# Output weights split in the attention drains, two tiles' rows loaded there, dense blocks multiplied first

## The edit

The output phase's weights, their high and low parts and the two row buffers get fixed places that outlive the attention phase. In layer 0's drain ScalarE makes the high parts of quarters 1, 2 and 3 and VectorE the low part of quarter 1; in layer 1's drain ScalarE makes all four high parts and VectorE the low parts of quarters 0, 1 and 2. The numbers in the lists are steps after the last projection: the last attention output belongs to step 4. The rows of the first two tiles are loaded in the drain. In layer 0 the output phase turns blocks 2 to 7 of tile 0 first and multiplies quarters 1, 2, 3 and then 0, where quarter 0 holds the merged columns; its identity products go from twice 14 calls to 6 calls. The two clears of the router's lists move to step 3.

```diff
@@ sync engine, attention phase
+                    if w_out is not None and e[1] == total - 4:
+                        sp.wait_ge(projected, 2 * total)
+                        for n in range(2):
+                            if not raw_out:
+                                p = total - NT + PT + n
+                                sp.wait_ge(stored[p % OR], 16 * (p // OR + 1))
+                            for rows, c in w_out["parts"]:
+                                t = ORDER[n]
+                                sp.dma_start(ring["out_rows"][:, n, c:c + rows.shape[1]], rows[t * P:(t + 1) * P])\
+                                  .then_inc(w_out["rows_in"][n], 16)
@@ scalar engine, attention phase
-                            for q, arrived in enumerate(w_out["loaded"]):
-                                act.dma_start(ring["w_out"][:, q], w_out["w"][q]).then_inc(arrived, 16)
+                            for q in w_out["sequence"]:
+                                act.dma_start(ring["w_out"][:, q], w_out["w"][q]).then_inc(w_out["loaded"][q], 16)
+                if e[0] == "OH":
+                    act.wait_ge(w_out["loaded"][e[1]], 16)
+                    act.copy(oh[:, e[1] * KW:(e[1] + 1) * KW, :], ring["w_out"][:, e[1]]).then_inc(out_high, 1)
@@ vector engine, attention phase
+                if e[0] == "OL":
+                    dve.wait_ge(out_high, split_high.index(e[1]) + 1)
+                    ks = slice(e[1] * KW, (e[1] + 1) * KW)
+                    dve.tensor_tensor(ol[:, ks, :], ring["w_out"][:, e[1]], oh[:, ks, :].bitcast(F32), ALU.subtract)
@@ scalar engine, output phase
-            w_high(0)
-            w_high(1)
+            if ME:
+                act.wait_ge(front_turned, 1)
+                act.copy(oTh[:, 0, KA:KD], ps_t[:, KA:KD, :]).then_inc(front_high, 1)
+            for q in late_high:
+                w_high(q)
...
-                if s == 1:
-                    w_high(2)
-                    w_high(3)
@@ vector engine, output phase
-            dve.memset(aff, 0.0).then_inc(cleared, 1)
-            dve.memset(best, 0.0).then_inc(cleared, 1)
...
-            w_low(0)
+            if ME:
+                w_low(late_low[0])
+                front_low_part()
+                w_low(late_low[1])
             for s in range(STEPS):
+                if s == 3:
+                    lists_cleared()
...
+                    ks = slice(0, KA if n == 0 and ME else KD)
+                    dve.tensor_tensor(oTl[:, n % 2, ks], ps_t[:, ks, :], oTh[:, n % 2, ks].bitcast(F32), ALU.subtract)\
+                       .then_inc(ol_out, 1)
+                    if n == 0:
+                        for q in late_low if not ME else ():
+                            w_low(q)
...
-                if s == 0:
-                    w_low(1)
-                if s == 1:
-                    w_low(2)
-                    w_low(3)
+                if s == 0 and ME:
+                    for q in late_low[2:]:
+                        w_low(q)
@@ tensor engine, output phase
-            def multiply(n, part):
+            def multiply(n, part, begin=0, end=WQ - 1):
                 b = n % 2
+                if n == 0 and ME and part == begin:
+                    pe.wait_ge(front_low, 1)
                 if part == 0:
                     pe.wait_ge(ol_out, n + 1)
...
+                if n == 0 and part in late_low:
+                    pe.wait_ge(w_split, late_low.index(part) + 1)
...
-            keep_busy(pe, idle_bank, ident, 14 if ME else 7)
+            if ME:
+                turn_o(0, range(KA, KD), front_turned)
+                keep_busy(pe, idle_bank, ident, 6)
+                multiply(0, 1, 1, 0)
+                multiply(0, 2, 1, 0)
+                turn_o(0, range(KA))
+                multiply(0, 3, 1, 0)
             for s in range(STEPS):
                 for n in at_step(s, 1):
-                    turn_o(n)
-                    if n == 0:
-                        keep_busy(pe, idle_bank, ident, 14 if ME else 7)
+                    if n or not ME:
+                        turn_o(n)
+                    if n == 0 and not ME:
+                        keep_busy(pe, idle_bank, ident, 7)
                 for n in at_step(s, 2):
-                    multiply(n, 0)
+                    if n or not ME:
+                        multiply(n, 0)
+                    else:
+                        multiply(0, 0, 1, 0)
@@ encoder
+        ab_out = out_weights(a["w_out_ab"], "ab_out", "ab_rows", [(ob, A_OUT)], (1, 2, 3, 0),
+                             [(3, "OH", 1), (4, "OH", 2), (4, "OH", 3), (4, "OL", 1)])
+        c_out = out_weights(a["w_out_c"], "c_out", "c_rows", [(oc, 0)], (0, 1, 2, 3),
+                            [(2, "OH", 0), (2, "OL", 0), (3, "OH", 1), (3, "OL", 1), (4, "OH", 2), (4, "OH", 3), (4, "OL", 2)])
```

More of the change, by code:

```diff
@@ L224, with __init__ @@
 class Work:
-    def __init__(self, steps, turns, fresh, have, follows):
-        self.have, self.follows = have, follows
+    def __init__(self, steps, turns, fresh, have, follows, split_out=()):
+        self.have, self.follows, self.split_out = have, follows, split_out
         self.kinds = [st["kind"] for st in steps for _ in range(turns)]
@@ L309, in banded_order @@
                 events.append(("V", g))
+            events += [(kind, q) for at, kind, q in self.split_out if at == p - self.total]
         return events
@@ L444, in attention_phase @@
     skip = WQ if split else 0
-    work = Work(steps, turns, fresh, skip, follow is not None)
+    work = Work(steps, turns, fresh, skip, follow is not None, w_out["split"] if w_out else ())
     units, groups, events, batch0 = work.units, work.groups, work.events, work.batch0
@@ L450, in attention_phase @@
     own = N * WQ
+    oh, ol = ring["out_high"], ring["out_low"]
     gn = ph.sb("gn", [P, KD])
@@ L504, in attention_phase @@
     half_ready, tally = ph.sem("half_ready"), ph.sem("tally")
+    out_high = ph.sem("out_high")
     mask_in, roots_stored, roots_in = ph.sem("mask_in"), ph.sem("roots_stored"), ph.sem("roots_in")
@@ L918, in _ @@
             tile, stage = -1, 3
+            split_high = [e[1] for e in events if e[0] == "OH"]
             def tile_up_to(x):
@@ L1100, in choose, with output_phase @@
         chain.link(dve.match_replace(aff[rows, :], best[rows, e8], aff[rows, :], -1.0))
-def output_phase(nc, state, o_parts, arec, x_rows, gain, gain_col, w_router, ring, loaded, y_rows, h_rows, lists):
+def output_phase(nc, state, o_parts, arec, x_rows, gain, gain_col, w_router, ring, w_out, y_rows, h_rows, lists):
     ph = Phase(nc, state)
@@ L1111, in output_phase @@
     KW = KD // WQ
[L1112 to L1115, removed]
+    ph.sb("room", [P, 3 * KD * D + 2 * D])
+    wraw, ident, wh, wl, ob = ring["w_out"], ring["ident"], ring["out_high"], ring["out_low"], ring["out_rows"]
+    loaded, rows_in, sequence = w_out["loaded"], w_out["rows_in"], w_out["sequence"]
+    late_high = [q for q in sequence if q not in [x for _, kind, x in w_out["split"] if kind == "OH"]]
+    late_low = [q for q in sequence if q not in [x for _, kind, x in w_out["split"] if kind == "OL"]]
     wr, wg, gc = ph.sb("wr", [P, KD, NE]), ph.sb("wg", [P, KD, NE]), ph.sb("gc", [P, KD])
@@ L1118, in output_phase @@
     half = ph.sb("half", [P, 1])
-    ob = ph.sb("ob", [P, 2, D])
     xb = ph.sb("xb", [P, 2, D])
@@ L1156, in output_phase, with o_count @@
     OIN = len(o_parts) + ME
+    KA = A_OUT // P if ME else 0
+    front_turned, front_high, front_low = ph.sem("front_turned"), ph.sem("front_high"), ph.sem("front_low")
+    def o_count(n):
+        return 16 * (ME + OIN * (n // 2))
     STEPS = NT + 5
@@ L1181, in load_o @@
                                  arec.rearrange("s (t p) c -> t p s c", p=P)[ORDER[n]]).then_inc(o_in[b], 16)
-                for rows, c in o_parts:
+                for rows, c in o_parts if n >= 2 else ():
                     sp.dma_start(ob[:, b, c:c + rows.shape[1]], tiles(rows)[ORDER[n]]).then_inc(o_in[b], 16)
@@ L1244, in _ @@
                         act.wait_ge(multiplied, n - 1)
-                    act.copy(oTh[:, n % 2], ps_t[:, :, :]).then_inc(oh_out, 1)
+                    if n == 0 and ME:
+                        act.copy(oTh[:, 0, 0:KA], ps_t[:, 0:KA, :]).then_inc(oh_out, 1)
+                    else:
+                        act.copy(oTh[:, n % 2], ps_t[:, :, :]).then_inc(oh_out, 1)
                 for n in at_step(s, 3):
@@ L1276, in merge_start @@
                 b = n % 2
-                dve.wait_ge(o_in[b], OIN * 16 * (n // 2 + 1))
+                dve.wait_ge(o_in[b], o_count(n))
                 nb = rec[:, b, :, :, HD].rearrange("p s j -> p j s")
@@ L1296, in w_low @@
                 ks = slice(q * KW, (q + 1) * KW)
-                dve.wait_ge(high_w, q + 1)
+                if q in late_high:
+                    dve.wait_ge(high_w, late_high.index(q) + 1)
                 dve.tensor_tensor(wl[:, ks, :], wraw[:, q], wh[:, ks, :].bitcast(F32), ALU.subtract).then_inc(w_split, 1)
```

(76 more changed lines are left out.)

## The program it belongs to

```
def mixer_ab(h, w_in, ..., w_out):
    ...
    wgt = jax.nn.softmax(jnp.stack(lses, axis=0), axis=0)
    oa = jnp.einsum('gblh,gblhd->blhd', wgt, jnp.stack(outs, axis=0)).reshape(b, l, A_OUT)
    ...
    return jnp.concatenate([oa, ob], axis=-1) @ w_out

def encode(x, ...):
    for layer in range(DEPTH):
        h = rms_norm(x, norm_mix[layer])
        x = x + (mixer_ab(h, ...) if layer % 2 == 0 else mixer_c(h, ...))
        h = rms_norm(x, norm_ffn[layer])
        x = x + expert_choice_moe(h, w_router[layer], w_gate[layer], w_up[layer], w_down[layer])
    return x
```

## The kernel as it stood

| what | us |
|---|---|
| median of three runs | 3955.05 (3954.21 to 3955.1) |
| profiled execution: its own time | 3954.68 |
| profiled execution: span | 3952.9 |
| TensorE products, busy | 3809.3 (96%) |
| VectorE busy | 2642.7 (67%) |
| ScalarE busy | 2098.0 (53%) |
| layer 0: first instructions of the output phase | 1177.4 |
| layer 0: first product with output weights | 1193.44 |
| layer 0: first residual sum (`yb`) starts | 1204.9 |
| layer 1: first instructions of the output phase | 2813.6 |
| layer 1: first product with output weights | 2822.11 |
| layer 1: first residual sum starts | 2833.59 |

### Profiler output for the unedited kernel

How to read it: one execution, slowest core, us unless ns; L and a number is a source line. 1 busy time by engine, 2 the same in 40 slices (tenths; PEclk the granted TensorE clock), 3 DMA queues, 4 the chain that set the end, 5 groups by cost and what they waited for, 6 DMA issues and landing times. The chain is left out here.

```text
span 3952.9 us, 70851 instructions
## 1 busy us (share of the span) xinstructions
PE 3809.3 (96%) x25008; PEld 3578.8 (91%) x25008; DVE 2642.7 (67%) x5353; ACT 2098.0 (53%) x3836; POOL 855.7 (22%) x1367
## 2 busy tenths in 40 slices
PE   8999999999989989999999999999997999999998
PEld 8989989999988779999999989999886999999998
DVE  6565665676665577777777757777536777777775
ACT  6554554555542245655565546555323556655664
POOL 5132230333330011111111133332000111111112
PEclk9999999999999989999999999999998999999999
DMA  3000001122124378877887731000335788778874
GB/s 110 9 22 7 24 17 36 43 71 62 51 87 152 121 247 251 270 245 239 253 267 246 245 102 50 32 23 16 138 139 191 231 252 268 246 239 252 270 242 139
DMA packets 492026, 583.97 MB, mean 148 GB/s; under 512 B 21536, under 2 KB 447520, under 8 KB 491808
## 3 DMA queue, kind: packets, MB, share of 16 engines
q1 hardware_dynamic: 473952, 522.44, 40.9%
q0 software_dynamic: 15680, 50.34, 5.5%
q10 hardware_dynamic: 2176, 8.39, 0.5%
HBM read 514.89 MB, written 66.22 MB: 147 GB/s over the span
## 5 line engine op out<-in xcount | busy, mean ns | idle before, releaser
L1711 DVE TENSOR_TENSOR wl<-raw,wh 128x2048 fp32r<-128x2048 f32 x384 | 876.2, 2290 | 193.6 <-ACT wh L1654 157.6
L1654 ACT CAST wh<-raw 128x2048 fp32r<-128x2048 f32 x384 | 730.6, 1910 | 24.1 <-DMA raw<-in_w_gate 21.9
L1827 PE MATMUL ps_g<-xT,wh 128*128 128x384 f32 x2048 | 593.5, 356 | 0.5 <-DVE xT L1717 0.5
L1827 PE MATMUL ps_u<-xT,wh 128*128 128x384 f32 x2048 | 593.5, 356 | 0.0
L1829 PE MATMUL ps_u<-xT,wl 128*128 128x192 f32 x2048 | 477.3, 253 | 0.0
L1829 PE MATMUL ps_g<-xT,wl 128*128 128x192 f32 x2048 | 477.3, 253 | 0.0
L151 PE MATMUL psP<-ring_high,hTh 128*128 128x384 f32 (+1 forms) x1344 | 461.0, 343 | 12.0 <-DVE ring_low L810 5.7
L153 PE MATMUL psP<-ring_high,hTl 128*128 128x384 f32 (+1 forms) x1344 | 442.3, 329 | 0.0
L152 PE MATMUL psP<-ring_low,hTh 128*128 128x384 f32 (+1 forms) x1344 | 442.1, 329 | 0.0
L1059 PEld LDWEIGHTS psO<-V,pT 128*128 128x128 f32 x3456 | 418.5, 193 | 20.2 <-issue 10.3
L1059 PE MATMUL psO<-V,pT 128*128 128x64 f32 x3456 | 416.7, 273 | 4.8 <-ACT pT L746 3.1
(11 more groups left out here) (214 smaller groups left out, 7732.7 us busy)
## 6 DMA issues: line engine op xcount, KB each, us to landing
raw<-in_w_gate SPq DMA_DIRECT2D x128, 1024.0 KB, 6.5
raw<-in_w_up SPq DMA_DIRECT2D x128, 1024.0 KB, 6.4
raw<-in_w_down SPq DMA_DIRECT2D x128, 1024.0 KB, 7.2
xb<-in_x SPq DMA_DIRECT2D x72, 256.0 KB, 2.8
out_y<-yb SPq DMA_DIRECT2D x24, 512.0 KB, 2.6
h_rows<-hb SPq DMA_DIRECT2D x24, 512.0 KB, 2.9
ring_raw<-in_w_a SPq DMA_DIRECT2D x24, 384.0 KB, 3.9
xb<-in_x SPq DMA_DIRECT2D x12, 512.0 KB, 4.5
```

Source lines behind the costliest of these rows:

```text
L1654: act.copy(wh[:, j % SPL], raw[:, j % RAW]).then_inc(w_high, 1)
L1711: dve.tensor_tensor(wl[:, j % SPL], raw[:, j % RAW], wh[:, j % SPL].bitcast(F32), ALU.subtract)\
L1827: both = lambda **fl: pe.matmul(ps[:, f, 0:2 * CAP], wh[:, j % SPL, k, fs], xT[:, k].rearrange("p h c -> p (h c)"), **fl)
```

## Timing with the edit

New time over old: 0.9979, so close to no change.

The kernel takes 3948.31 us (median of twelve runs, 3942.86 to 3953.29) against 3955.79 us before (twelve runs, 3954.21 to 3958.95): ratio 0.9979, interval 0.997 to 0.9988. The gain of 7.5 us is clear of the noise and just under 0.2%.

What follows compares the result with a forecast made beforehand. Almost the whole span was taken as TensorE work, with VectorE becoming the limit in layer 0's output phase. Sum: 3955.05 - 6.5 + 0.7 - 2.0 + 2.0 = 3949.3 us, range 3945.5 to 3953.5.

Steps and rivals of the forecast that it cites:

- layer 0's dense blocks: Layer 0's output phase: tile 0's six dense blocks are multiplied while the merge runs; tile 1's products start 6.5 us earlier.
- Tile 0's products were to end 8.1 us sooner: Layer 0's output phase: tile 0's products end near 1196.5 instead of 1204.6.
- VectorE as the new limit: Layer 0, before tile 2 is turned: VectorE has three merges (about 3.5 us), three quarters, and tiles 0 and 1's low parts.
- Layer 0's drain: After the last attention output: cast (1.90) and low part (2.29) end about level with the last store; 0.7 us lost with row loads.
- The strongest rival: Both drains: row loads queue ahead of attention stores, VectorE's outputs wait; with delayed low parts over 8 us lost, 3957 us.
- Layer 1's output phase: Start of layer 1's output phase: turning waited for the rows; with them there early, products begin some 2 us sooner.
- Layer 1's drain, the step that missed: Layer 1's drain: quarter 0's low part (2.29 us) precedes a copy in VectorE's queue; 1.7 us charged, 0.3 at the end.
- layer 1 comes out even: Layer 1 as a whole: 2.0 us gained by early rows against 2.0 us lost in the drain.

## Review

### Why the prediction was right, and where a step of it missed

The forecast was 3949.3 us, within 0.2% of before; the kernel took 3948.31 against 3955.79. The sum had four terms.

**The main cause: layer 0's dense blocks.** The prediction said that the six dense blocks of tile 0 are multiplied while the attention groups are merged, so that tile 1's products start 6.5 us sooner. They started 22.8 us into the output phase instead of 28.9: 6.1 us. With the rest of the change kept, but tile 0 multiplied only as a whole behind its merge, the kernel took 3956.57 us, as long as before (ratio 1.0001, 0.9992 to 1.0011), and tile 1's products started 28.6 us in; with layer 1's part of the change alone it took 3956.61 us. With the change in layer 0 alone it took 3949.72 us (ratio 0.9981). The gain is therefore these products moved under the merges; splitting weights and loading rows in the drain belongs to it and brings next to nothing by itself in layer 0 (3956.57 against 3956.61 us). Two sizes on the way were off. Tile 0's products were to end 8.1 us sooner; the first residual sum started 21.5 instead of 27.5 us into the phase, 6.0 us sooner. And the sum carried the 6.5 us through to the end, while the turning of the first residual sum gained only 4.5 us: behind TensorE's waits the clock was low for 3.4 us in tile 1's products. In the four profiles with the dense blocks first this gain was 3.7 to 5.0 us, and the whole phase up to the first gather of expert rows took 218.2 to 221.0 us, against 224.0 to 226.5 in the four without.

**VectorE as the new limit.** Forecast from its queue: low parts of 2.29 us and merges of about 3.5 us. TensorE indeed waited 2.40 us for the merge of tile 1 and 2.33 us for that of tile 2. That is why the 13 us by which the first product moved forward became 6 at tile 1.

**Layer 0's drain.** Charged with 0.7 us; it took 18.8 us from the weight loads to the next phase instead of 18.3: 0.5 us. The strongest rival, that the loads of two tiles' rows hold up the attention stores, did not come: VectorE's last three outputs in layer 0's drain started 1.74 and 2.07 us apart after the change, and 1.74 and 2.06 us apart before (the one wait for a store took 1.84 and 1.70 us), and in layer 1's drain no output waited for a store. The prediction also said that with fewer identity products the first products may run at the low clock but wait for merges anyway. Both halves showed. In the profile of the full change the clock was high when the phase began; in two of the four profiles with this order it stayed low until 4.6 and 5.0 us into the phase, the first six turnings took 1.51 us instead of 0.85, and tile 1's products started 22.9 and 22.8 us in all the same, since TensorE then waited 1.84 and 1.57 us for the merge of tile 1 instead of 2.40.

**Layer 1's output phase.** The gain was put at 2 us and measured 3.2 us (first product 5.3 instead of 8.5 us in). Rows that are there early were half of the mechanism. The prediction read the start of the turning as a wait for the rows, but before the change TensorE ran seven identity calls for 3.32 us there and waited only 0.17 us behind them. The change also drops these calls, which had been overlooked; by these rows the early rows alone would have brought 0.17 us in such an execution (an estimate). Of the 3.2 us, 2.1 were left at the first gather of expert rows (211.8 us instead of 213.9).

**Layer 1's drain, the step that missed.** The prediction charged a fixed 1.7 us because quarter 0's low part stands ahead of a copy in VectorE's queue, and 0.3 us at the end. At a high clock the low part's delay had shrunk to 0.7 us by the last output (31.9 us after the weight loads with it, 31.2 with the low part one step later), and from the last output to the next phase it took 3.1 us instead of 2.6. What was missed is TensorE's clock. In the profile of the full change this drain took 40.2 us instead of 34.7: the clock fell to its low level (granted clock 0.50) 16.6 us before the drain's end, and 24 products took 5.22 instead of 2.79 us. The same drain at the high clock took 35.0 us in the profile of layer 1's part alone, so 5.2 of the 5.5 us go with the clock. An early fall (16 us before the end) came with the early low part in two profiles of three (40.2, 40.1 and 35.0 us), without it in none of three (34.7, 34.1, 34.1; there the clock fell 3.4 to 5.6 us before the end), and with identity products in the idle time in none of two (34.9 and 36.7 us, fallen 3.6 and 7.4 us before the end). That so few profiles split this way may still be chance. What ends most of the idle time there is ScalarE's work, for 1.00 us before the change and 1.18 us after; the early low part adds a wait of 0.64 us behind it. In the times, layer 1's part alone took 3956.61 us at a mean clock of 0.9842, and 3952.68 us at 0.9856 with the identity products, though it then has more to do. So "layer 1 comes out even" held roughly in the sum (3948.31 for both layers, 3949.72 for layer 0 alone), but by other terms: 3.2 us gained at the first product and 2.1 at the gather, under 1 us lost in the drain where its clock stays high, and 5.2 us more where it falls early. At equal clock (a fit over the executions, one level for each kernel and one slope for the mean clock) layer 1's part alone is 1.6 us below before.

The Trainium skill ("TensorE: Matmul & The Clock Gate", section "What's actually happening") says that the array's clock has two states, throttled by default and released by activity. The trace agrees: in short stretches of the two output phases the recorded clock is 1.00 or 0.50 of 2.4 GHz, and 0.65 in a stretch of 3 us holds both. Its section "HAM oscillation — how this bites in real kernels" says that a wait for a transfer between groups of products throttles the engine again; in the profile of the full change the clock fell behind waits of 1.18 us for ScalarE and 0.64 us for VectorE. The first section also says, of a kernel's start, that the same kernel shows different numbers of slow products from run to run; here one and the same drain took 35.0 us in one profile and 40.1 in another.

**What stays open.** In the full change, identity products in the idle time of layer 1's drain brought nothing measurable (3948.61 against 3948.31 us), so the link from that idle time to the clock is supported by layer 1's part alone and by the profiles, and not settled. Three numbers speak against a large part for it. The full change had a mean clock of 0.9851 ± 0.0004 and layer 0's part alone 0.9852 ± 0.0002, although only the first has the early low part; 16 us more at the low level would lower the mean of an execution by 0.002 (an estimate: half of 16 in 3950 us). The profile with the early fall had a mean clock of 0.986, above the average of its kernel. And the profiles were at the low level for 103 to 126 us in all, at most 17 us of that in this drain; where the rest comes from was not followed up. Nor is it known why the stage between the first gather and layer 1's weight load, which the change leaves alone, took about 2 us less in the four profiles with the dense blocks first (1375.2 to 1375.9 us, against 1377.3 to 1378.4). That the variant with the low part one step later (3945.47 us) is faster than the full change is likely, but their intervals overlap.

### What to carry to other kernels

When a matrix product waits for one slow operand, look whether most of its contraction is ready: blocks that do not depend on the merge can open the accumulation, and the late block closes it. Before giving an engine extra work in a drain, look at which instruction follows in its queue and who waits for that; one step later, where the engine idles for a long product, the same work cost nothing that shows here (a drain of 34.1 us with it, and 34.1 without the split). Compare stages and the granted clock before subtracting two spans: here 3 us of the 5.5 us between two profiles arose before the change acted. Look also at where a low stretch of the clock lies after a change: here it moved from identity products into tile 1's products and took back about 1.5 of 6 us.

### What was not expected of the hardware

- The mean granted clock of one kernel varied from 0.983 to 0.987 between executions of the full change, and its time with it, from 3953.29 to 3942.86 us: 1.9 us for each 0.001 in the fit over all executions. That is more than most terms of the sum.
- The same instructions with the same idle time (TensorE busy 1.82 and 1.83 us of 3) were followed by a fall of the clock in one execution and not in another.
- A wait can hide the low clock: with the first 5 us of layer 0's output phase at granted clock 0.50 or at 1.00, tile 1's products started 22.8 us in, since TensorE then waited for the merge in both executions (1.57 and 2.40 us).
